# Loading w_down of experts 6 to 30 from ScalarE's DMA queue in a mixture-of-experts layer

### What is the reference?

```python
def expert_block(args):
    e, tok = args
    xb = ht_pad[tok]
    gu = xb @ w_gu[e] + b_gu[e]                     # w_gu[e]: 1024 x 2048, 8 MB
    gate = jnp.minimum(gu[:, :D_FF], SWIGLU_LIMIT)
    up = jnp.clip(gu[:, D_FF:], -SWIGLU_LIMIT, SWIGLU_LIMIT)
    act = (up + 1) * (gate * jax.nn.sigmoid(SWIGLU_ALPHA * gate))
    return act @ w_down[e] + b_down[e]              # w_down[e]: 1024 x 1024, 4 MB
```

### What was edited?

For experts 6 to 30 the four slices of w_down are issued by ScalarE, on its queue, after the sigmoid of the expert before and behind the same wait on `half_free`; SyncE leaves them out. w_gu of all experts, and all of the first six and of the last, stay on SyncE. The helper that gives the source of a load moves out of SyncE's block. The loop for overfull experts keeps its loads on SyncE.

```diff
+        def source(e, j, n):
+            i = j % 4
+            src = gu_v[e, j // 4] if j < KD else dn_v[e, 0]
+            return src[:, i * HALF:(i + n) * HALF]
...
-                    if j == first:
+                    if j == first and not (FIRST_FOURS <= e < NE - 1 and j >= KD):
                         sp.wait_ge(half_free, PER * e + j + size - HALVES)
                         load(e, j, size)
...
-            def pair(q, more=True):
+            def load_down(e):
+
+                for j in range(KD, PER):
+                    first, size = unit(e, j)
+                    if j == first:
+                        pos = half_of(e, j)[0]
+                        act.wait_ge(half_free, PER * e + j + size - HALVES)
+                        act.dma_start(room(pos, size), source(e, j, size)).then_inc(half_full[pos], 16)
+
+            def pair(q, more=True, loads=True):
                 take_sigmoid(2 * q)
+                if loads and FIRST_FOURS <= 2 * q + 1 < NE - 1:
+                    load_down(2 * q + 1)
                 take_rows(2 * q, 0)
                 take_sigmoid(2 * q + 1)
+                if loads and FIRST_FOURS <= 2 * q + 2 < NE - 1:
+                    load_down(2 * q + 2)
                 if more:
                     take_gathered(q + 1)
```

More of the change, by code:

```diff
@@ L378, in build_layer @@
         LANDED = landings()
+        gu_v = w_gu.rearrange("(e i) p k n -> e i p (k n)", e=NE)
+        dn_v = w_down.rearrange("(e i) p k n -> e i p (k n)", e=NE)
+        def source(e, j, n):
+            i = j % 4
+            src = gu_v[e, j // 4] if j < KD else dn_v[e, 0]
+            return src[:, i * HALF:(i + n) * HALF]
         block = ctx.enter_context(nc.Block())
@@ L437, in _ @@
                         sp.dma_start(xs[:, t, :], x[0, t * P:(t + 1) * P, :]).then_inc(xs_in, 16)
[L439 to L445, removed]
             def load(e, j, n):
                 pos = half_of(e, j)[0]
-                sp.dma_start(room(pos, n), span(e, j, n)).then_inc(half_full[pos], 16)
+                sp.dma_start(room(pos, n), source(e, j, n)).then_inc(half_full[pos], 16)
             def take_over(pos):
@@ L520, in _ @@
                                 sp.wait_ge(again_free, UNITS * (2 * (r * (NE // 2) + m) + h) + i + 1)
-                                sp.dma_start(room(2 * i, 2), span(2 * m + h, 2 * i, 2)).then_inc(again_full[i], 16)
+                                sp.dma_start(room(2 * i, 2), source(2 * m + h, 2 * i, 2)).then_inc(again_full[i], 16)
             for t in range(NT):
@@ L732, in _ @@
                 with act.Fori(NE // 2, ROUNDS * NE // 2 - 1) as q:
-                    pair(q)
-                pair(ROUNDS * NE // 2 - 1, more=False)
+                    pair(q, loads=False)
+                pair(ROUNDS * NE // 2 - 1, more=False, loads=False)
             root(NT)
```

### Where does the old version spend its time?

One profiled execution on the slowest core, in us unless ns is written; L12 is line 12 of the kernel. 1 busy time (PEld: TensorE's weight loads), 2 busy tenths in 40 slices (PEclk: granted clock), 3 DMA queues, 4 the chain that ended last, 5 costly groups with the idle time before them and its releaser, 6 DMA issues.

```text
span 1113.6 us, 11106 instructions
## 1 busy us (share of the span) xinstructions
PE 1057.9 (95%) x4894; PEld 506.9 (46%) x4894; DVE 316.4 (28%) x546; ACT 101.7 (9%) x167; POOL 25.3 (2%) x22
## 2 busy tenths in 40 slices
PE   9989998999999999998989999989899989999996
PEld 7845445454545454544444434343433324343442
DVE  1698887512122121212121211212121202021214
ACT  0021112110101010101010101000101001010101
POOL 3500000000000000000000000000000000000000
PEclk9999999999999999999999999999999999999998
DMA  9943796799999999999999999999999999999993
GB/s 298 412 162 141 283 416 252 307 428 427 428 431 431 431 431 430 430 429 433 428 429 431 433 429 433 428 431 431 432 430 431 426 431 431 431 430 434 427 416 134
DMA packets 28787, 437.84 MB, mean 393 GB/s; under 512 B 3616, under 2 KB 4192, under 8 KB 6624
## 3 DMA queue, kind: packets, MB, share of 16 engines
q1 hardware_dynamic: 28336, 436.86, 93.0%
q10 hardware_dynamic: 400, 0.23, 0.1%
HBM read 435.80 MB, written 1.05 MB: 392 GB/s over the span
## 4 chain that ended last, share of the span: by engine, by line
PE 53%; DMA 41%; DVE 4%; SPq 1%; issue 0%; ACT 0%; DVEq 0%
DMA arena<-in_w_gu_dram 39%; PE bank L1093 22%; PE bank L858 10%; PE bank L1136 9%; PE wide L1060 5%; DMA br_row<-in_b_router_dram 2%; PE bank L1052 2%; PE bank L1076 1%; PE bank L1104 1%; DVE gate_n L1390 1%; PE bank L1124 1%; PE bank L1028 0%; DVE arena L1303 0%; PE wide L839 0%; PE wide L1065 0%
## 5 line engine op out<-in xcount | busy, mean ns | idle before, releaser
L1093 PE MATMUL bank<-arena,feat 128*64 128x512 f32 x2048 | 473.8, 612 | 34.7 <-DMA arena<-in_w_gu_dram 34.4
L1093 PEld LDWEIGHTS bank<-arena,feat 128*64 128x64 f32 x2048 | 205.6, 141 | 287.5 <-issue 186.6
L1136 PE MATMUL bank<-arena,work 128*64 128x512 f32 x1024 | 226.8, 596 | 0.5
L1652 DVE TENSOR_SCALAR work<-bank 128x512 f32<-128x512 f32 x32 | 22.1, 691 | 419.3 <-PE bank L1093 419.3
L1136 PEld LDWEIGHTS bank<-arena,work 128*64 128x64 f32 x1024 | 70.8, 137 | 140.8 <-issue 127.8
L1684 DVE COPY feat<-bank 64x512 f32<-64x512 f32 x32 | 22.0, 689 | 236.7 <-PE bank L1124 236.7
L858 PE MATMUL bank<-arena,work 128*128 128x512 f32 x144 | 63.8, 593 | 0.0
L707 ACT ACTIVATE bank<-work 128x512 f32<-128x512 f32 x32 | 19.3, 602 | 477.6 <-DVE work L1652 477.6
L1060 PE MATMUL wide<-feat,work 128*128 128x512 f32 x128 | 59.2, 605 | 0.9 <-DVE feat L1684 0.9
L1052 PEld LDWEIGHTS bank<-work,xs 128*128 128x128 f32 x480 | 54.7, 192 | 9.4 <-issue 9.4
L1052 PE MATMUL bank<-work,xs 128*128 128x128 f32 x480 | 57.6, 278 | 0.0
(11 more groups left out here) (180 smaller groups left out, 500.9 us busy)
## 6 DMA issues: line engine op xcount, KB each, us to landing
arena<-in_w_gu_dram SPq DMA_DIRECT2D x44, 4096.0 KB, 44.1
arena<-in_w_down_dram SPq DMA_DIRECT2D x22, 4096.0 KB, 44.6
arena<-in_w_gu_dram SPq DMA_DIRECT2D x18, 2048.0 KB, 19.6
arena<-in_w_gu_dram SPq DMA_DIRECT2D x32, 1024.0 KB, 16.7
arena<-in_w_down_dram SPq DMA_DIRECT2D x9, 2048.0 KB, 18.5
arena<-in_w_down_dram SPq DMA_DIRECT2D x16, 1024.0 KB, 21.3
arena<-in_w_in_dram SPq DMA_DIRECT2D x14, 1024.0 KB, 22.5
arena<-in_w_gu_dram SPq DMA_DIRECT2D x4, 3072.0 KB, 45.0
```

Source lines behind the costliest of these rows:

```text
L1093: mm = pe.matmul(ps[half * CAP:(half + 1) * CAP, :], xg[:, k, i, :], w[:, col:col + 512], start=(k == 0 and j == 3), stop=(last and j < 3))
L1136: mm = pe.matmul(down_ps[part:part + CAP, :], actT[:, k % 4, k // 4, :], w[:, (k % 2) * D + half * 512:(k % 2) * D + (half + 1) * 512], st ...
L1652: dve.tensor_scalar(gate_c, gate_ps[:, :], SW_LIMIT, None, ALU.min).then_inc(gate_clamped, 1)
```

### How long did it take before?

| | |
|---|---|
| median of 3 runs | 1118.11 us (1117.45 to 1118.45) |
| the profiled execution's own time | 1115.32 us |
| its span in the profile | 1113.6 us |
| TensorE matmuls busy | 1057.9 us (95%) |
| VectorE, ScalarE busy | 316.4 us (28%), 101.7 us (9%) |
| SyncE's DMA queue (q1) | 436.86 MB, 93.0% of the 16 DMA engines' span |
| ScalarE's DMA queue (q10) | 0.23 MB, 0.1% |
| chain that ended last | TensorE 53%, DMA 41% (of it loads of w_gu 39%) |

### What happened to the run time?

Slower: a run takes 0.68% more time than it did.

The kernel with the change takes 1125.44 us (median of 4 runs, 1124.21 to 1126.99), the one before beside it 1118.05 us: a ratio of 1.0068, 95% interval 1.0055 to 1.0082, so slower by 7.4 us (6.1 to 9.2), or 0.7%. Timed once more it took 1127.04 against 1118.43 us (1.0080, 1.0051 to 1.0109), 8.6 us (5.7 to 12.2).

A forecast was written before the change was run, and what follows sets the result against it. The prediction took the DMA stream of weights, at 430 GB/s, to bound the kernel where the change acts. It summed 1118.1 + 9.75 us, less a little for unfinished w_down, to 1127.2 us, range 1120.5 to 1131.5.

The forecast's parts named there:

- the stream sets the pace, and its rate doesn't change: From 950 to 1055 us the DMA engines are always busy with weights at 430 GB/s; the change removes no byte.
- The way to a faster kernel, two queues that draw more than one: Over 720 us of stream, 1.5% more rate would give 10.8 us against 9.75, about 1117 us; chance of faster 0.07.
- the queues share the rate half and half, so that w_down overtakes: If the engines serve both queues alike, w_down's 4.19 MB land beside w_gu at half of 430 GB/s.
- The 19.5 us worked out from half of the rate: Time for one expert's w_down, 4.19 MB, to land on ScalarE's queue at half of 430 GB/s.
- a third of the rate: Case of a smaller share for ScalarE's queue: 22.2 us carry 3.2 MB ahead, and the cost is 7.4 us.
- w_down has landed whole before the w_gu that TensorE stands still for: w_down lands whole before the awaited w_gu half, which comes later by 4.19 MB / 430 GB/s = 9.75 us.
- the 22.2 us from sigmoid to wait: From the sigmoid at 1003.34 to the end of the next w_gu wait at 1025.55; w_down was to land within it.
- Which wait is the last: TensorE's last wait for weights is for w_gu of expert 30, ending at 1054.67; 58.9 us of own work remain.
- it is paid once, not per expert: The 9.75 us delay occurs once, as the stream stays full and w_gu is still two units ahead.
- The sum, 9.75 us less a little: Whole kernel: 1118.1 + 9.75, less a little where w_down isn't quite finished, 1127.2 us; chance of slower 0.85.

### Why was the prediction right, and what it left out?

The main cause: in a kernel that the weight stream bounds, the change let 4 MB of w_down land ahead of the w_gu that TensorE was standing still for. With two queues as with one the engines moved 430 GB/s (484 to 950 us), so this w_gu (its last four slices) came later by up to 4.19 MB / 430 GB/s = 9.75 us; in the traces the change costs 9.1 us. Done in one queue, by swapping two loads of expert 30, it costs 11.8 us, of which 9.74 us are the later landing; with half of the bytes ahead the landing moved by 4.91 us; with w_down of experts 28 to 30 back in the order of use nothing is left (1117.41 against 1117.9 us), although 22 of 25 loads still go through ScalarE's queue.

- **That the stream sets the pace, and its rate doesn't change: right.** The DMA share is 1.00 from 484 to 950 us in both kernels. The way to a faster kernel, two queues that draw more than one, didn't come: 430 against 430 GB/s. The Trainium skill, in "DMA: Bandwidth & Descriptors", section "Issuing engines are not separate DMA queues", has the loads of all issuing engines run on the same 16 DMA engines and interleave. The traces agree.
- **That the queues share the rate half and half, so that w_down overtakes: right.** With w_down of expert 30 alone on ScalarE's queue, that queue carried 3.60 of 6.86 MB, 110 packets against 110, while both had work. The 19.5 us worked out from half of the rate were too short for a whole load: one of 4 MB landed 24.5 us after its issue (median), as nothing of it moves at first (2.8 us with expert 30 alone), or the load before it on its queue is still under way. The Trainium skill, same page, section "Queues, rings and completion order", has each DMA engine take turns between its queues packet by packet; 110 against 110 packets agree. That the 7.4 us measured are also what the prediction gave for a third of the rate is chance.
- **That w_down has landed whole before the w_gu that TensorE stands still for: right, by little.** The prediction gave it the 22.2 us from sigmoid to wait of the kernel before; the wait itself moved back, to 27.2 us behind the issue (1009.87 to 1037.06). This w_down, of expert 29, landed 26.8 us after its issue, 0.4 us ahead of the end of the wait (the one w_down issued on ScalarE's queue from 1005 to 1015 us):

```profile
arena<-in_w_down_dram ACTq DMA_DIRECT2D x1, 4096.0 KB, 26.8
```

- **Which wait is the last: wrong, without effect.** The prediction had it at expert 30. After the change it is that of expert 29; from there TensorE waits for no weights, and its own work to the end takes 88.1 us, where work and a wait of 0.53 us took 88.05 before.
- **That it is paid once, not per expert: right.** The waits of experts 12, 19, 25 and 29 end 11.6, 11.4, 11.4 and 11.5 us later than before, 2.5 us of that from ahead of the change; and in the traces moving a single load cost as much as moving all (9.7 against 9.1 us).
- **The sum, 9.75 us less a little, 9.1 us in all: right within the noise.** Measured were 7.4 us (6.1 to 9.2), and 8.6 us (5.7 to 12.2) when timed again; the traces, less their late beginnings, show 9.1 and 9.6 us. What makes the first median lower than its trace stays open; the kernel before alone ranges from 1114.4 to 1120.7 us over 21 runs on two chips.
- **What the sum left out: TensorE's clock.** It slows the matmuls behind some waits. With half of w_down of expert 30 ahead in one queue the last 32 awaited matmuls took 9.43 us instead of 7.09 (granted clock 0.75), and 2.4 us were lost by it; with all of w_down ahead, 1.7 us. In the change it fell on a wait of expert 29 whose matmuls took 8.79 us before and 9.80 after, and the result hardly moved: from the start of that group to the end are 88.1 us in both.

### What carries over to other kernels?

When one stream of loads sets the pace, count the bytes that land ahead of what the consumer waits for and are used behind it: bytes over rate is the delay, paid once, and it is given back if the order is put right before the last wait. A second queue changes neither the rate nor the bytes, but it gives up the order, since its loads take their share of the rate as soon as they start (here about half). If loads must go to another queue, let the last ones before the tail go in the order of use.

### What did the runs show of the hardware that was not expected?

- A wait can cost more than its length. TensorE's next 32 matmuls took 8.74 us after a wait of 10.27 us, 9.43 after 5.43, 9.09 after 5.08 and 8.79 after 2.63 (this one in the kernel before too), against 7.09 us after 0.53 and also after 2.97 us. At 7.09 us the granted clock was 1.00 (2.4 GHz); over the groups of 8.74, 9.43, 9.09 and 8.79 us it was 0.81, 0.75, 0.78 and 0.80 on average, so part of each ran at 1.2 GHz. How much is lost doesn't follow the length of the wait in these rows.
- While two queues both have work they move nearly as many packets each, so the bytes go by the size of the packets: 52.5% for w_down beside w_gu loads of 4 MB (110 against 110 packets), 72% where the smaller loads of expert 31 had come up (113 against 106 packets, 3.70 against 1.43 MB).
